# The per-token normalisation of an mLSTM chunk moved from VectorE to ScalarE

### What is the reference?

```python
def mlstm_block(carry, blk):            # one block of L tokens of one head
    ...
    S = jnp.einsum('bhtd,bhsd->bhts', q, k) * D
    num = jnp.einsum('bhts,bhsd->bhtd', S, v) + decay0[..., None] * jnp.einsum('bhtk,bhkv->bhtv', q, C0)
    nq = jnp.sum(S, axis=-1) + decay0 * jnp.einsum('bhtk,bhk->bht', q, n0)
    h = num / jnp.maximum(jnp.abs(nq), jnp.exp(-m))[..., None]
    ...
    C = dL[..., None, None] * C0 + jnp.einsum('bhs,bhsk,bhsv->bhkv', wL, k, v)
    n = dL[..., None] * n0 + jnp.einsum('bhs,bhsk->bhk', wL, k)
    return (C, n, mL), h

def head_layernorm(h):
    mu = jnp.mean(h, axis=-1, keepdims=True)
    hc = h - mu
    out = hc * lax.rsqrt(jnp.mean(hc * hc, axis=-1, keepdims=True) + EPS)
    ...

def mixer_layer(x, c, ...):
    ...
    h = rmsnorm(x, g_norm) * (1 + scale) + shift
    u = jnp.einsum('btd,de->bte', h, w_in)
    xp, zp, q, k, v, o, zm, ig, fg = jnp.split(u, _split_points(), axis=-1)
    y_pool = pool_mixer(xp, pool_buf, start, w_pool, pool_scale) * jax.nn.silu(zp)
    ...
    hm, (C1, n1, m1) = mlstm_sequence(qh, kh, vh, igh, lfh, C0, n0, m0)
    hm = head_layernorm(hm).astype(x.dtype) * g_head
    y_m = hm * jax.nn.sigmoid(o) * jax.nn.silu(zm)
    y = jnp.einsum('bte,ed->btd', jnp.concatenate([y_pool, y_m], axis=-1), w_out)
    x = x + gate * y
```

### What does the change do?

`hnorm` goes from VectorE to ScalarE. It computes (x - mean) * r as r * x + (-mean * r): ScalarE's activation takes a scale and an offset per partition, and GpSimd makes the offset with a second operation after the power. In the order of work the unit `hn` of the chunk before now comes after `cb`, ScalarE's copy of the state, where it was ahead of it.

```diff
--- before.py
+++ after.py
@@ -157,7 +157,7 @@
             lead = [("poolo", m.mi, i, "prompt")] + lead
         for j in range(4):
             c = (m.mi, i, tg, j)
-            yield lead + flush(hn) + [("cb",) + c] + pooling[j]
+            yield lead + [("cb",) + c] + flush(hn) + pooling[j]
             lead = []
             after = [("kv", m.mi, i, tg, j + 1)] if j < 3 else [("kv", m.mi, i, 2, 0)] if samples else []
             early = [("cbs", m.mi, i, {1: 1, 3: 2}[j])] if samples and j in (1, 3) else []
@@ -804,6 +804,15 @@
             act.wait_ge(*over("PT", *c))
             act.activation(out=vaug[cc][:, 0:256], in_=banks[ring.bank[("kv",) + c]][:, 0:256], func=AF.Identity).then_inc(*did("act_va", "va", *c))
 
+        def hnorm(c):
+            m, ti, cols, lc, cc = chunk(c)
+            t = stt[cc]
+            p2 = chunk_before(c, 2)
+            if p2:
+                act.wait_ge(*over("full", "tr", *p2))
+            act.wait_ge(*over("pow", *c))
+            act.activation(out=hn[cc][:], in_=banks[4 + cc][:, 0:256], func=AF.Identity, scale=t[:, 12:13], bias=t[:, 13:14]).then_inc(*did("act_hn", "hn", *c))
+
         def cb(c):
             m, ti, cols, lc, cc = chunk(c)
             p = chunk_before(c, 1)
@@ -861,6 +870,8 @@
                 kv(tuple(a))
             elif what == "cb":
                 cb(tuple(a))
+            elif what == "hn":
+                hnorm(tuple(a))
             elif what == "cbs":
                 cbs(*a)
 
@@ -1150,15 +1161,6 @@
             dve.scalar_tensor_tensor(out=PT[cc][:], in0=banks[ring.bank[("kv",) + c]][:, 384:512], scalar=wLT[:, at:at + 1], in1=(maskS if ti == SAMPLE_TILE else maskT)[:],
                                      op0=ALU.mult, op1=ALU.mult).then_inc(*did("dve_PT", "PT", *c))
 
-        def hnorm(c):
-            m, ti, cols, lc, cc = chunk(c)
-            t = stt[cc]
-            p2 = chunk_before(c, 2)
-            if p2:
-                dve.wait_ge(*over("full", "tr", *p2))
-            dve.wait_ge(*over("pow", *c))
-            dve.tensor_scalar(out=hn[cc][:], in0=banks[4 + cc][:, 0:256], scalar1=t[:, 6:7], scalar2=t[:, 12:13], op0=ALU.subtract, op1=ALU.mult).then_inc(*did("dve_hn", "hn", *c))
-
         def tr(c):
             m, ti, cols, lc, cc = chunk(c)
             mi, h, tg, j = c
@@ -1234,8 +1236,6 @@
             elif what == "kv":
                 kv(tuple(a))
                 S(tuple(a))
-            elif what == "hn":
-                hnorm(tuple(a))
             elif what == "tr":
                 tr(tuple(a))
             elif what == "upds":
@@ -1359,7 +1359,9 @@
                 c = tuple(a)
                 t = stt[NUM[c] % 2]
                 pool.wait_ge(*over("st4", *c))
-                pool.tensor_tensor(out=t[:, 12:13], in0=t[:, 11:12], in1=mhalf[:, 0:1], op=ALU.pow).then_inc(*did("pool_pow", "pow", *c))
+                pool.tensor_tensor(out=t[:, 12:13], in0=t[:, 11:12], in1=mhalf[:, 0:1], op=ALU.pow).then_inc(*did("pool_rs", "rs", *c))
+                pool.wait_ge(*over("rs", *c))
+                pool.tensor_scalar(out=t[:, 13:14], in0=t[:, 6:7], scalar1=t[:, 12:13], scalar2=-1.0, op0=ALU.mult, op1=ALU.mult).then_inc(*did("pool_pow", "pow", *c))
 
     @block.sync
     def _(sp):
```

### What does the profiler show before the change?

The page is one execution under the profiler, slowest core; times in us unless marked ns, Lnnn a source line. Parts: engine busy times, 40 slices in busy tenths (PEclk is TensorE's granted clock), DMA queues, the critical chain, the costliest instruction groups (busy, mean ns, idle before and its releaser), DMA issues.

```text
span 1516.3 us, 27680 instructions; the slowest of 8 cores (1503.3 to 1516.3 us)
## 1 busy us (share of the span) xinstructions
PE 1326.6 (87%) x8064; PEld 733.5 (48%) x8064; DVE 925.9 (61%) x2230; ACT 575.3 (38%) x920; POOL 339.7 (22%) x427
## 2 busy tenths in 40 slices
PE   2589999989899999998689988988686599999997
PEld 2355555545355555554346454645332255555543
DVE  0316777767536777774536757676633536777785
ACT  5323343325433433343534433434322524333411
POOL 4112324422101223221102112222111111232210
PEclk9979999999989999999879999999898799999999
DMA  9999469496600422528601451726278500430636
GB/s 195 138 165 222 46 150 143 107 224 217 255 15 2 105 12 95 139 80 214 236 14 31 31 126 17 140 22 141 106 95 228 177 15 2 105 69 38 134 73 143
DMA packets 96953, 169.36 MB, mean 112 GB/s; under 512 B 18805, under 2 KB 77661, under 8 KB 91179
## 3 DMA queue, kind: packets, MB, share of 16 engines
q1 hardware_dynamic: 45723, 141.86, 35.5%
q0 software_dynamic: 51088, 25.74, 14.5%
HBM read 150.43 MB, written 42.89 MB: 127 GB/s over the span
## 4 chain that ended last, share of the span: by engine, by line
PE 62%; DVE 13%; DMA 11%; issue 6%; POOL 2%; ACT 2%; DVEq 1%; SPq 1%; another core or an unknown queue 0%; POOLq 0%; ACTq 0%
PE ps L559 37%; PE ps L520 8%; PE ps L591 6%; DVE sb_yo L1083 4%; DMA sb_ycatT<-w_ada 3%; DMA sb_xpT<-x 3%; DMA sb_xsn<-x 3%; PE ps L578 2%; DMA sb_pslot<-w_out 1%; PE ps L624 1%; PE kvb L608 1%; DVE sb_Call L1188 1%; DMA sb_pslot<-scrP 1%; DVE sb_yo L962 1%; PE ps L596 1%
## 5 line engine op out<-in xcount | busy, mean ns | idle before, releaser
L559 PE MATMUL ps<-sb_hT,sb_hslot 128*128 128x512 bf16 (+1 forms) x2304 | 501.1, 368 | 45.0 <-DVE sb_xpT L1060 19.8
L559 PEld LDWEIGHTS ps<-sb_hT,sb_hslot 128*128 128x128 bf16 x2304 | 213.2, 99 | 285.4 <-issue 74.1
L559 PE MATMUL ps<-sb_hT,sb_pslot 128*128 128x512 bf16 (+1 forms) x1152 | 251.7, 370 | 4.4 <-DMA sb_pslot<-scrP 4.4
L1362 POOL TENSOR_TENSOR sb_stt<-sb_stt,sb_mhalf 128x1 f32<-128x1 f32 x132 | 72.6, 550 | 735.9 <-DVE sb_stt L1197 735.3
L805 ACT ACTIVATE sb_vaug<-ps 128x256 bf16<-128x256 f32 x132 | 50.6, 383 | 411.1 <-DVE sb_PT L1150 405.0
L559 PEld LDWEIGHTS ps<-sb_hT,sb_pslot 128*128 128x128 bf16 x1152 | 106.1, 99 | 116.1 <-issue 15.4
L591 PE MATMUL ps<-sb_hslot,sb_hT 128*128 128x256 bf16 x1056 | 139.8, 276 | 0.0
L520 PE MATMUL ps<-sb_hslot,sb_ycatT 128*128 128x512 bf16 x528 | 126.3, 395 | 10.1 <-DVE sb_yv L949 6.5
L520 PE MATMUL ps<-sb_pslot,sb_ycatT 128*128 128x512 bf16 x528 | 120.8, 382 | 6.0 <-DMA sb_pslot<-w_out 3.4
L591 PEld LDWEIGHTS ps<-sb_hslot,sb_hT 128*128 128x128 bf16 x1056 | 103.7, 99 | 40.8 <-issue 4.5
L1170 DVE SCALAR_TENSOR_TENSOR sb_ycatT<-ps,sb_vecT,sb_gm 128x128 bf16<-128x128 bf16 x264 | 79.8, 344 | 49.0 <-PE ps L642 43.0
(11 more groups left out here) (212 smaller groups left out, 1862.0 us busy)
## 6 DMA issues: line engine op xcount, KB each, us to landing
sb_hslot<-scrH SPq DMA_DIRECT2D x12, 2560.0 KB, 18.9
sb_pslot<-scrP SPq DMA_DIRECT2D x18, 1024.0 KB, 13.6
sb_xpT<-x SPq DMA_DIRECT2D x34, 512.0 KB, 21.9
y<-sb_yo SPq DMA_DIRECT2D x33, 512.0 KB, 3.7
sb_xsn<-x SPq DMA_DIRECT2D x27, 512.0 KB, 8.1
sb_hslot<-w_in POOLq DMA_DIRECT2D x20, 512.0 KB, 27.6
scrH<-sb_hslot SPq DMA_DIRECT2D x4, 2560.0 KB, 10.9
scrP<-sb_pslot SPq DMA_DIRECT2D x6, 1024.0 KB, 9.1
```

The costliest lines, as they stand in the source:

```text
L559: ins = pe.matmul(banks[b][:, 0:gr.n], lhsT=W[:, kc, col:col + 128], rhs=hT[:, kc, gr.cols], start=kc == 0, stop=kc == 7)
L1362: pool.tensor_tensor(out=t[:, 12:13], in0=t[:, 11:12], in1=mhalf[:, 0:1], op=ALU.pow).then_inc(*did("pool_pow", "pow", *c))
```

### How long did it take before?

| what | value |
|---|---|
| time, two runs | 1520.22 and 1560.91 us (median 1540.56) |
| the profiled execution | 1517.88 us |
| its span, slowest core (1503.3 to 1516.3) | 1516.3 us |
| TensorE matmul busy | 1326.6 us, 87% |
| VectorE busy | 925.9 us, 61% |
| ScalarE busy | 575.3 us, 38% |
| GpSimd busy | 339.7 us, 22% |
| chain that ended last | TensorE 62%, VectorE 13%, DMA 11%, issue 6%, GpSimd 2%, ScalarE 2% |

### What was expected?

TensorE was taken to bound the time where the change acts. 12 us won less 5 us lost gave 7 us saved from the lower run's 1520 us: 1513 us, expected between 1498 and 1536 us.

### What happened to the run time?

Run time went down by 0.65%.

| what | before | after |
|---|---|---|
| median of all runs | 1520.09 us (10 runs) | 1508.36 us (11 runs) |
| lowest and highest | 1514.91 and 1571.1 us | 1506.28 and 1512.99 us |
| ratio | | 0.9935, 95% interval 0.9919 to 0.9951 |
| span of the profiled execution, slowest core | 1516.3 us (core 6) | 1508.1 us (core 4) |
| its VectorE busy | 925.9 us | 865.9 us |

What follows compares the result with a forecast made beforehand.

Steps and rivals of the forecast that it cites:

- TensorE is the limit where the change acts, and what leaves VectorE is mostly beside the path: Between the input projection's matmuls TensorE is busy 80.00 of 80 us; of 117 us off VectorE, nearly all is beside the path.
- VectorE's queue advances 0.9 us per chunk: Without the normalisation and its wait for GpSimd's power, VectorE's queue advances about 0.9 us per chunk sooner.
- A third of 37.9 us of TensorE's waits goes, 12 us: TensorE's waits for VectorE's PSUM copies, 19.8 us for pooling columns and 18.1 us for q, shrink by a third, 12 us.
- ScalarE gains 51 us of work: ScalarE gains 132 reads of 128x256 from PSUM, at its v copy's 383 ns: 51 us on an engine 40% busy.
- The result comes 0.5 to 1 us later, slack of 1.09 us holds, 5 us are lost: Normalised chunk 0.5 to 1 us later; 1.09 us slack holds mostly; 5 us for exceptions and PSUM drains queued on ScalarE.
- The state's copy ahead of the normalisation counted as a delay: On ScalarE, the state copy ahead of the normalisation, with a hand-over, was counted in the result's 0.5 to 1 us delay.

### Why was the prediction right, and which of its steps were not?

The forecast was 1513 us, a gain of 7 us made of 12 us won and 5 us given back, and the change measured 0.9935 of the kernel before, a gain of 9.9 us, 1508.36 us. The main cause is that VectorE no longer stops in its queue, for GpSimd's power and then for 0.54 us of normalising, ahead of the window additions and the copy of q that TensorE waits for. TensorE's waits for that copy fell from 18.1 to 4.3 us. With the wait for the power alone put back into VectorE's queue they were 17.5 us and the gain was gone (0.9985, interval 0.994 to 1.003); with an operation of the old form alone they were 11.1 us; with both, and without GpSimd's offset operation, 17.8 us. The gain also needs the new order on ScalarE: with the old order there, the median span of the cores whose granted clock was 0.940 or more was 1508.9 us, beside 1510.3 before and 1500.0 after.

- **TensorE is the limit where the change acts, and what leaves VectorE is mostly beside the path.** Right: VectorE lost 60 us of busy time and its wait of 45.7 us, and the kernel 9.9 us.
- **VectorE's queue advances 0.9 us per chunk.** Right in kind and low where it mattered: in the chunk read from both traces the copy of q came 1.46 us sooner, 1.34 us of it the wait and the work. The forecast had no term for VectorE's window additions, which share their time with GpSimd's: with the wait alone put back, VectorE did no work there and its copy of q still came as late as before (6.09 us after the last statistics operation, 6.02 before, 4.56 after), because the two later additions, beside GpSimd's from their start, took 3.00 us (2.41 after) and the operation behind them 1.28 us (0.69 before, 1.29 after).
- **A third of 37.9 us of TensorE's waits goes, 12 us.** The sum came near by luck: a third of each was forecast, and measured were three quarters of one and nothing of the other. The waits for q gave 13.8 of their 18.1 us; those for the pooling columns gave nothing (19.8 and 19.4). These come four times, once a block, and the timeline of the kernel before shows VectorE ahead of each busy with the scans of the gates (for the second, from 409.89 to 419.53 us), with no normalisation ahead.
- **ScalarE gains 51 us of work.** Too small: it measured 132 operations of 560 ns, 73.9 us. The copy of v that the estimate went by has neither a scale nor an offset per token and takes 383 ns; with a scale per token it was 471 ns, with both 560 ns. The Trainium skill's page "ScalarE: Activation LUTs" says, in its section "What ACT_TABLE_LOAD costs", that each per-partition operand adds about 93 ns; this case's steps are 88 and 89 ns.
- **The result comes 0.5 to 1 us later, slack of 1.09 us holds, 5 us are lost.** The size was near (7.0 us), the place only in part: the waits behind the normalisation in ScalarE's queue were named, those for the normalised chunk were not what grew. These stayed (5.9 and 5.4 us). The loss is in ScalarE's queue: 4.9 us more at the sample states' copies, of which the last has the normalisation directly ahead of it (it ended at 841.07 us, the copies ran to 841.88, and TensorE's matmul started at 842.02 after 1.45 us of waiting), and 2.1 us more at the copy of v.
- **The state's copy ahead of the normalisation counted as a delay.** This step failed. It was taken as a cost only, and is what keeps the gain: with the normalisation ahead of the copy, as the order of before had it, TensorE waited 17.3 us for the state in place of 0.2 us, and the kernel took 1.003 of the kernel before (0.9984 to 1.0076), so all of the gain was gone.

What remains open is the rest of the spans, by the median of the cores whose clock was 0.940 or more. With the wait put back it rose by 15.7 us over the kernel after, where the waits for q and for the normalised chunk rose by 13.2 and 1.5. With the work put back it rose by 19.7 us, where these rose by 6.8 and 5.8. With both put back it rose by 40.6 us, where these two and the sample states' rose by 27.9 (19.6, 7.3 and 1.0); the mean granted clock of the cores counted was 0.944 there and 0.952 in the kernel after. Which part of the rest is the clock and which is other work was not isolated.

### What carries over to other kernels?

Read an engine's queue and not its busy time: an operation that waits for a third engine stops all behind it, and moving it pays by what stood behind it. At the new place put it after whatever the bounding engine needs next, or the same wait is only paid elsewhere; here the move without the swap in the order left nothing of the gain. Look also at what the neighbours of the moved work now overlap with: here it decided how much a wait of 0.86 us cost.

### What did the runs show of the hardware?

- VectorE's additions with both inputs in SBUF and GpSimd's operations exclude each other for whole operations. An addition of 128x526 took 0.71 us when it started first, and then GpSimd's power stretched from 0.55 to 0.91 us; it took 1.02 us when GpSimd's addition was half through, 1.45 us when that had just begun, and 2.62 us behind a GpSimd product of 128x1024. In each of these three cases it ended 0.55 to 0.57 us after GpSimd's operation. The Trainium skill's page "SBUF — State Buffer", in its section "Who interferes with whom", calls it an exclusive lock that goes to whoever issues first; the trace agrees with that. The first starter here gained 0.24 us per addition (943 to 704 ns) without any edit to it.
- An operation of one element per partition on GpSimd takes 0.27 us for the offset, and 0.17 us passed between the power's end and its start; started together with VectorE's addition of 128x526 it took 0.79 us.
- ScalarE's read of 128x256 from PSUM took 383 ns plain, 471 ns with a scale per partition and 560 ns with an offset as well.
